# Where seven products' results are kept and which engine forms the lows and sums: one edit of a two-layer diffusion step

## The chip, the cores and the metric

The kernel runs on one core of a Trainium2 chip. The metric is the device time of one launch in microseconds (us). Three runs of the kernel before took 1937.48, 1937.67 and 1938.61 us; their median is 1937.67. One more execution was profiled, and all rows below are from it.

The core's engines run their own instruction streams and meet only at semaphores: TensorE (PE in the rows; PEld is its weight loading), VectorE (DVE), ScalarE (ACT), GpSimd (POOL) and SyncE (SP), which here does nothing but issue DMA transfers.

## The reference

640 tokens (128 of a prompt, then 512 of an image grid, 64 wide) of 1024 features pass through two layers. Layer 0 mixes tokens by an mLSTM, layer 1 by a retention. Each mixer is followed by a feed-forward network with a width-3 convolution between its two matrix products, and every sub-layer is scaled and shifted by a modulation vector that comes from a linear map of the conditioning.

```python
def conv_ffn(u, w_up, conv_w, conv_b, w_down, grid):   # D_MODEL 1024, D_FF 2816
    h = u @ w_up                                       # 1024 -> 2 x 2816
    h = dwconv3(h, conv_w, conv_b)                     # over tokens, within rows of the grid
    g, up = jnp.split(h, 2, axis=-1)
    return (jax.nn.gelu(g, approximate=True) * up) @ w_down

for i in range(DEPTH):                                 # DEPTH = 2
    sh1, sc1, g1, sh2, sc2, g2 = modulation(cond, ada_w[i], ada_b[i])   # silu(cond) @ w + b
    u = rmsnorm(x, norm_gain[i, 0]) * (1 + sc1) + sh1
    y = mlstm_mixer(u, ...) if i % 2 == 0 else retention_mixer(u, ...)
    x = x + g1 * rmsnorm(y, norm_gain[i, 1])
    u = rmsnorm(x, norm_gain[i, 2]) * (1 + sc2) + sh2
    x = x + g2 * rmsnorm(conv_ffn(u, ...), norm_gain[i, 3])
```

## The kernel before

**High and low.** All data are fp32. TensorE multiplies in a shorter format, so each operand is split into a high (a rounded copy, made by ScalarE) and a low (operand minus high, made by VectorE or GpSimd), and each product is three matmuls: high by high, high by low, low by high.

**The feed-forward network.** Its 22 tiles of 128 features are done in three parts of 6, 8 and 8 tiles (0, 1 and 2), in each of the two layers. A part first makes its tiles (gate and up projections, convolution, gelu, product, high and low of the product), then `last_down` adds the part's share of the down projection: four units of weights, and for each unit five runs, one for each chunk of 128 tokens. Five PSUM banks take the five runs, and VectorE copies them out or adds them up (L2138, L2140).

Part 0 is plain: per tile 48 matmuls for the gate and 48 for the up half (L2289), the centre tap of the convolution on ScalarE (L1338, L1340), the two side taps on VectorE straight from PSUM (L2036), gelu on ScalarE, product (L2048) and its low (L2054) on VectorE.

Parts 1 and 2 are *seven parts*, four stretches in all. The projection of a tile is seen as a 2 by 2 block product (two halves of the tokens, two halves of the features) and formed with seven block products instead of eight, each of 12 matmuls of 320 columns (L2830). They need sums of blocks of u and sums of blocks of the weights, and afterwards combinations of the seven results. The names: `p1`, `p2`, `p6`, `p7`, `q5`, `q3` and `c21` are products or what has accumulated in a bank after them; C11, C12, C21 and C22 are the four result blocks (C11 and C21 gate, C12 and C22 up).

- Sums of u, high and low (`form_sums`): once per layer, by GpSimd, during part 0: ten instructions on 128x1280 (L743 to L752), then four lows (L757); ScalarE makes the four highs (L1392). They lie in the upper halves of `y_tok` and elsewhere, and part 0's second half of the down projection needs `y_tok` again.
- Sums of weights: four per tile by GpSimd (L767, L768, L774, L777); ScalarE makes highs (L1410); VectorE makes the lows of the sums (L2063: 1024, 512 and 1024 columns); GpSimd makes the gate's low (L770) and the low of the activation (L783).
- Results: ScalarE copies banks into SBUF (`pair_mem`), VectorE combines copy and bank into SBUF (C12 at L2087, C22 at L2110, C11 at L2116); C21 stays in PSUM. ScalarE does the centre tap (L1413), VectorE the side taps (L2077), of which those of C11, C12 and C22 read SBUF; product at L2101.

TensorE's order of products for tile t is fixed in code: p6 and q5 of tile t, p1 of tile t+1, p7 of t, p2 of t+1, c21 and q3 of t. So p1 of a tile is issued in the middle of the tile before and waits for the gate's low and for the taps that last read its bank.

**The fifth modulation part** (`P_GAP`, the first third of layer 1's modulation) is a row product of 8 steps, each with 4 matmuls on 1 MB of weights (`gap_step`, L2267; loads by SP, L461), then a turn of the row into columns (`ada_turn`, L2276). Before, it runs during the first group of layer 1's retention; its loads go to places in `hT` and `row_mem`. Other parts run elsewhere with loads at L453 of the same size.

**What sets the order.** There is no planner: each engine's instructions are in the order of the code, and semaphore waits that are written out hold it back. SP issues loads in order, so a load that waits holds all loads behind it.

## Time and profile before

| | us |
|---|---|
| median of three runs | 1937.67 |
| the profiled execution | 1935.02 |
| its span in the profile | 1933.2 |
| TensorE busy | 1822.4 (94%) |
| VectorE busy | 1107.9 (57%) |
| ScalarE busy | 726.2 (38%) |
| GpSimd busy | 541.6 (28%) |

The span is what the trace covers, from the first instruction to the last. A busy time is the sum of an engine's recorded instructions; one engine's instructions can overlap by some hundredths of a microsecond. An engine's wait is put down to the instruction that came last before it went on. The granted clock is the share of TensorE's full 2.4 GHz, so 0.5 is its lower level of 1.2 GHz.

The rows by which the stretches of this kernel are found, in this execution: part 0 of layer 0 up to 482.68 us, its down projection up to 523.5; the seven parts at 523.51 to 638.12, 692.55 to 807.50, 1588.69 to 1703.70 and 1758.15 to 1872.88.

### The profile page before, as it was taken

To read this page: it belongs to the slowest core of one execution; us is meant where nothing else is said; L and a number is where in the kernel's file an instruction comes from. 1 tells how busy PE (TensorE), PEld (TensorE's weight loads), DVE (VectorE), ACT (ScalarE), POOL (GpSimd) and SP (SyncE) were. 2 spreads that over 40 slices of the span, in tenths; PEclk is the share of its full clock that TensorE was granted. 3 is DMA by queue.
4 is the path that set the end of the run, shared out by engine and by line. 5 is a ranking of instruction groups with operands and counts; after the bars stand their busy time and mean duration, and the time that the engine had idled before them with its cause. 6 is when DMAs were issued, how large, how long until landed. Compare 5 with 4: busy or idle time off the path is not lost.

```text
span 1933.2 us, 26472 instructions
## 1 busy us (share of the span) xinstructions
PE 1822.4 (94%) x10759; PEld 1619.4 (84%) x10759; DVE 1107.9 (57%) x1766; ACT 726.2 (38%) x1116; POOL 541.6 (28%) x375
## 2 busy tenths in 40 slices
PE   6999999989988998999999999999998998899888
PEld 5778987689888888878899999996788988888887
DVE  4426356677489469765243433435257739955983
ACT  4333244444255234553322222233144325533552
POOL 3101110071466156330000000000007236615632
PEclk9999999999999999999999999999999899999999
DMA  9935433712332312426222323226512222232241
GB/s 278 343 117 86 68 120 118 269 44 67 109 83 60 109 55 66 153 96 227 109 77 72 104 71 97 72 82 247 183 44 98 77 66 68 75 108 56 66 153 55
DMA packets 190661, 215.03 MB, mean 111 GB/s; under 512 B 8347, under 2 KB 157587, under 8 KB 185683
## 3 DMA queue, kind: packets, MB, share of 16 engines
q1 hardware_dynamic: 176291, 184.80, 31.3%
q0 software_dynamic: 6176, 17.90, 3.1%
q10 hardware_dynamic: 8080, 10.74, 1.7%
...
## 4 chain that ended last, share of the span: by engine, by line
PE 68%; DVE 20%; issue 5%; ACT 3%; POOL 2%; DMA 2%; SPq 0%; DVEq 0%; POOLq 0%; ACTq 0%
PE PJ L2289 16%; PE AT L2299 12%; PE PJ L2299 9%; PE PJ L2468 8%; DVE sq L2077 8%; PE PJ L2830 6%; PE PJ L2439 3%; DVE w_low L2063 2%; PE AT L2256 1%; PE AT L2671 1%; PE AT L2687 1%; PE PJ L2343 1%; DVE h_both L1603 1%; DVE sq L2101 1%; DVE uT L1586 1%
## 5 line engine op out<-in xcount | busy, mean ns | idle before, releaser
L2289 PE MATMUL PJ<-h_both,w_high 128*128 128x320 f32 x1536 | 295.0, 314 | 17.1 <-DVE sq L2036 17.1
L2289 PEld LDWEIGHTS PJ<-h_both,w_high 128*128 128x128 f32 x1536 | 244.5, 191 | 20.3 <-issue 19.3
L2830 PE MATMUL PJ<-h_both,w_high 128*128 128x320 f32 x896 | 202.6, 314 | 52.2 <-DVE sq L2077 40.5
L2077 DVE SCALAR_TENSOR_TENSOR sq<-pair_mem,cols,sq 128x127 f32<-128x127 f32 (+2 forms) x256 | 199.1, 818 | 30.6 <-ACT sq L1413 28.3
L2830 PEld LDWEIGHTS PJ<-h_both,w_high 128*128 128x128 f32 x896 | 147.9, 188 | 65.4 <-issue 61.7
L2468 PE MATMUL PJ<-w_high,h_both 128*128 128x256 f32 (+1 forms) x672 | 161.5, 330 | 0.0
L1633 DVE TENSOR_TENSOR ring_low<-ring,w_high 128x2048 fp32r<-128x2048 f32 x37 | 84.6, 2286 | 124.8 <-ACT w_high L1011 123.8
L2830 PE MATMUL PJ<-sums,w_high 128*128 128x320 f32 x640 | 141.7, 309 | 0.0
L2830 PE MATMUL PJ<-h_both,w_low 128*128 128x320 f32 x448 | 138.3, 309 | 0.0
L880 POOL TENSOR_TENSOR xT<-uT,XI 128x512 f32<-128x512 f32 x16 | 20.9, 1327 | 393.8 <-DVE uT L1916 188.8
L2468 PEld LDWEIGHTS PJ<-w_high,h_both 128*128 128x128 f32 x672 | 114.6, 190 | 19.0 <-issue 7.8
L1619 DVE TENSOR_TENSOR w_low<-ring,w_high 128x2048 fp32r<-128x2048 f32 (+1 forms) x32 | 79.0, 2470 | 66.8 <-ACT w_high L1399 61.5
L2289 PE MATMUL PJ<-h_both,ring_low 128*128 128x320 f32 x512 | 116.7, 309 | 0.0
L2299 PE MATMUL AT<-w_low,act_high 128*128 128x512 f32 x292 | 113.7, 389 | 0.0
L2299 PE MATMUL AT<-w_high,act_low 128*128 128x512 f32 x292 | 113.6, 389 | 0.0
L2299 PE MATMUL AT<-w_high,act_high 128*128 128x512 f32 x292 | 113.6, 389 | 0.0
L783 POOL TENSOR_TENSOR act_low<-sq,act_high 128x640 fp32r<-128x640 f32 x32 | 58.9, 1842 | 191.7 <-ACT act_high L1457 191.7
L2468 PE MATMUL PJ<-ring_low,h_both 128*128 128x256 f32 (+1 forms) x336 | 110.5, 329 | 0.0
L2830 PEld LDWEIGHTS PJ<-sums,w_high 128*128 128x128 f32 x640 | 107.1, 188 | 0.0
L1410 ACT ACTIVATE w_high<-ring 128x1024 fp32r<-128x1024 f32 x64 | 67.3, 1057 | 89.0 <-PE AT L2299 48.4
L2830 PE MATMUL PJ<-sums,w_low 128*128 128x320 f32 x320 | 98.8, 309 | 0.0
L770 POOL TENSOR_TENSOR w_low<-ring,w_high 128x1024 fp32r<-128x1024 f32 x32 | 80.9, 2528 | 47.1 <-ACT w_high L1410 47.0
...
## 6 DMA issues: line engine op xcount, KB each, us to landing
...
```

What stands on the lines that cost most here:

```text
L770: pool.tensor_tensor(w_low[0][:, 0:1024], ring[slot][:, 0:1024], w_high[0][:, 0:1024].bitcast(F32), ALU.subtract).then_inc(gate_low, 1)
L783: pool.tensor_tensor(act_low[:, at, :], conv[:, 1, :], act_high[:, at, :].bitcast(F32), ALU.subtract).then_inc(act_ready, 1)
L1410: a.activation(w_high[s][:, lo:hi], src, ACT.Copy).then_inc(out, 1)
L1619: v.tensor_tensor(w_low[s][:, 0:wide], ring[s][:, 0:wide], w_high[s][:, 0:wide].bitcast(F32), ALU.subtract).then_inc(l_split[s], 1)
L1633: v.tensor_tensor(ring_low[s][:, :], ring[s][:, :], w_high[s % 2][:, :].bitcast(F32), ALU.subtract).then_inc(l_split[s % 2], 1)
L2063: v.tensor_tensor(w_low[s][:, lo:hi], src, w_high[s][:, lo:hi].bitcast(F32), ALU.subtract).then_inc(out, 1)
L2077: ins = v.scalar_tensor_tensor(o, z, cols[:, col:col + 1], o, ALU.mult, ALU.add)
L2289: ins = pe.matmul(PJ[:, s, b, 0:HALF], w[:, at + k * step:at + k * step + P], x[:, k, b * HALF:(b + 1) * HALF], start=(k == 0 and n == 0), ...
L2299: ins = pe.matmul(bank, x[:, k0 + k, c * P:(c + 1) * P], w[:, at], start=(first and k == 0 and n == 0), stop=(last and k == nk - 1 and n = ...
L2439: ins = pe.matmul(PJ[:, s, b, 0:HALF], w[:, k * 256 + m * P:k * 256 + (m + 1) * P], x[:, k, b * HALF:(b + 1) * HALF], start=(k == 0 and n ...
L2468: ins = pe.matmul(out, x[:, k, c * P:(c + 1) * P], w[:, :, at] if w is w_high_both or w is low_both else w[:, at], start=(k == 0 and n == ...
L2830: ins = pe.matmul(bank, w[slot][:, cut], x[:, k, :], start=(first and k == 0 and n == 0), stop=(k == 3 and n == 2), skip_group_check=not f ...
```

## The change

Five edits go together.

1. **Results in PSUM.** C11, C12 and C22 are written to PSUM banks instead of SBUF: C12 in place in the up bank, C22 in bank AT 0, C11 in AT 1 and AT 2 in turn. `pair_mem` keeps only three copies that ScalarE makes (of p1, u2 and u3). All side taps now read PSUM. The up half's centre tap on ScalarE is two instructions instead of one, and VectorE's up taps are six instead of four, since C12 and C22 no longer lie side by side. Order of banks and waits in the down projections changes with that (`SEVEN_BANKS`, `bank_free`).
2. **All lows on VectorE.** The gate's low (128x1024) and the activation's low (128x640) go from GpSimd to VectorE. GpSimd makes only the four weight sums of a tile, at once for the whole tile, two when the third weight sum's low is done, two when the fourth's is.
3. **Sums of u on VectorE.** The ten instructions and the four lows go from GpSimd to VectorE, spread over tiles 2 to 5 of part 0 (`form_sum`, `sum_low_part`); ScalarE's highs of them come a tile later.
4. **The fifth modulation part moved.** Its eight steps run in the down projection of part 0 of layer 0: two after run 3, two after run 7, two after run 11, two after run 13 of the 20 runs, and the turn after run 16. The loads of even steps go to `pair_mem`, those of odd steps to the upper halves of `y_tok` after the last low of the sums of u. VectorE's modulation with the result and GpSimd's `write_rows(2, 0)` move along.
5. Semaphores, bank lists and tallies follow.

The core of the diff:

```diff
+        p1_copy, u2_copy, u3_copy = (pair_mem[:, n * HALF:(n + 1) * HALF] for n in range(3))
+        gap_places = ((pair_mem[:, 0:UNIT],), tuple(y_tok[:, c, WIDE:2 * WIDE] for c in range(4)))
+        SEVEN_BANKS = (PJ[:, 0, 1, :], PJ[:, 0, 0, :], AT[:, 3, :], AT[:, 1, :], AT[:, 2, :])
+        C22_BANK = AT[:, 0, 0:HALF]
+        C11_BANKS = (AT[:, 1, 0:HALF], AT[:, 2, 0:HALF])
-        GAP_STEPS = {1: (0, 1), 2: (2, 3), 3: (4, 5), 4: (6, 7)}
+        GAP_AT = {3: (0, 1), 7: (2, 3), 11: (4, 5), 13: (6, 7)}
...
             def load_gap(k):
-                if k == 2:
-                    sp.wait_ge(xs_ready, 2 * CH)
-                if k >= 4:
-                    sp.wait_ge(gap_made, k - 3)
-                sp.dma_start(gap_units[k % 4], ada_unit(P_GAP, k)).then_inc(early_more[k % 4], 16)
+                n = GAP_N + k
+                if k == 1:
+                    sp.wait_ge(usum_low, 4)
+                sp.wait_ge(early_made[n % 2], n // 2)
+                if k % 2 == 0:
+                    sp.dma_start(gap_places[0][0], ada_unit(P_GAP, k)).then_inc(early_full[0], 16)
+                else:
+                    sp.dma_start(y_tok[:, 0:4, WIDE:2 * WIDE], ada_unit(P_GAP, k).rearrange("p (c m) -> p c m", m=WIDE)
+                                 ).then_inc(early_full[1], 16)
...
# GpSimd
-            def form_sums(layer):
-            def low_product(layer, q, n0):
...
                 if q > 0:
-                    pool.wait_ge(w12_low, q)
-                link(pool.tensor_tensor(w_sum1, raw[0], raw[2], ALU.add))
+                    pool.wait_ge(w3_low, q)
+                pool.tensor_tensor(w_sum1, raw[0], raw[2], ALU.add).then_inc(w12_ready, 1)
                 pool.tensor_tensor(w_sum2, w_sum1, raw[3], ALU.add).then_inc(w12_ready, 1)
-                pool.wait_ge(gate_high, q + 1)
-                pool.tensor_tensor(w_low[0][:, 0:1024], ring[slot][:, 0:1024], w_high[0][:, 0:1024].bitcast(F32),
-                                   ALU.subtract).then_inc(gate_low, 1)
                 if q > 0:
-                    pool.wait_ge(w3_low, q)
+                    pool.wait_ge(w4_low, q)
                 pool.tensor_tensor(w_sum3, raw[2], raw[3], ALU.add).then_inc(w3_ready, 1)
                 pool.tensor_tensor(raw[2], w_sum2, raw[1], ALU.add).then_inc(w4_ready, 1)
...
# VectorE, seven_part (loop from n0 - 2 instead of n0 - 1)
-                            v.tensor_tensor(up_whole[t % 2][:, HALF:TOK], UP_BANKS[t % 2], up_whole[t % 2][:, HALF:TOK],
-                                            ALU.subtract).then_inc(c22_ready, 1)
+                            v.tensor_tensor(C22_BANK, UP_BANKS[t % 2], u3_copy, ALU.subtract).then_inc(c22_ready, 1)
+                        if before:
+                            v.wait_ge(acth_ready, tiles_done(layer, t - 1))
+                            v.tensor_tensor(act_low[:, at, :], conv[:, 1, :], act_high[:, at, :].bitcast(F32), ALU.subtract
+                                            ).then_inc(act_ready, 1)
                         if ahead:
-                            v.tensor_tensor(half, SECOND_BANK, half, ALU.add).then_inc(c11_ready, 1)
+                            v.tensor_tensor(C11_BANKS[(t + 1) % 2], SECOND_BANK, p1_copy, ALU.add).then_inc(c11_ready, 1)
+                        if t + 2 < n1:
+                            v.wait_ge(gate_high, t + 3)
+                            low(0, 0, 1024, ring[t % 2][:, 0:1024], gate_low)
...
# VectorE, part 0
                         for tile in range(2, tiles):
                             up_pair(tile, tile, tile % 2, wide=LAST_UNITS[0][1][2] * WIDE if tile == tiles - 1 else UNIT)
+                            if tile < 6:
+                                form_sum(tile - 2)
+                            if tile >= 4:
+                                sum_low_part(tile - 4)
+                        sum_low_part(2)
+                        sum_low_part(3)
...
# TensorE, last_down
                             down_run(part, n, c).then_inc(run_done, 1)
+                            if part == 0 and layer == 0:
+                                for k in GAP_AT.get(CH * n + c, ()):
+                                    early_step(GAP_N + k, P_GAP, k)
+                                if n == 3 and c == 1:
+                                    ada_turn(P_GAP)
# TensorE, seven_part
                             if t >= 2:
-                                pe.wait_ge(c12_ready, t - 1)
+                                pe.wait_ge(up_taps, t - 1)
                             product(UP_BANKS[t % 2], 0, 1536, sum_high[0], sum_low[0], True).then_inc(q5_full, 1)
```

How the edits move instructions, at three places. First VectorE within a seven part, from the combination for C22 to the six side taps of the gate. Before (the lows here are those of the third weight sum; `pair_mem` is SBUF, AT and PJ are PSUM):

```order
L2110 TENSOR_TENSOR pair_mem<-PJ,pair_mem 128x320 [waits u3_out,q5_full]
L2116 TENSOR_TENSOR pair_mem<-PJ,pair_mem 128x320 [waits p1_out,p2_full]
L2063 TENSOR_TENSOR w_low1<-pair_mem,w_high 128x512 [waits w3_high]
L2077 SCALAR_TENSOR_TENSOR sq<-pair_mem,cols,sq 128x127 [waits gate_conv]
L2077 SCALAR_TENSOR_TENSOR sq<-pair_mem,cols,sq 128x3x63
L2077 SCALAR_TENSOR_TENSOR sq<-PJ,cols,sq 128x5x63
L2077 SCALAR_TENSOR_TENSOR sq<-pair_mem,cols,sq 128x127 [waits dve_own]
L2077 SCALAR_TENSOR_TENSOR sq<-pair_mem,cols,sq 128x3x63
L2077 SCALAR_TENSOR_TENSOR sq<-PJ,cols,sq 128x5x63
```

After, at the same place:

```order
L2104 TENSOR_TENSOR AT<-AT,pair_mem 128x320 [waits u3_out,q5_full]
L2108 TENSOR_TENSOR act_low<-sq,act_high 128x640 [waits acth_ready]
L2115 TENSOR_TENSOR AT<-PJ,pair_mem 128x320 [waits p1_out,p2_full]
L2057 TENSOR_TENSOR w_low1<-pair_mem,w_high 128x512 [waits w3_high]
L2057 TENSOR_TENSOR w_low0<-ring0,w_high 128x1024 [waits gate_high]
L2071 SCALAR_TENSOR_TENSOR sq<-AT,cols,sq 128x127 [waits gate_conv]
L2071 SCALAR_TENSOR_TENSOR sq<-AT,cols,sq 128x3x63
L2071 SCALAR_TENSOR_TENSOR sq<-PJ,cols,sq 128x5x63
L2071 SCALAR_TENSOR_TENSOR sq<-AT,cols,sq 128x127 [waits dve_own]
L2071 SCALAR_TENSOR_TENSOR sq<-AT,cols,sq 128x3x63
L2071 SCALAR_TENSOR_TENSOR sq<-PJ,cols,sq 128x5x63
```

The activation's low has come in behind the combination for C22, the gate's low of a later tile (`gate_high`) behind the low of the third weight sum, and the taps read only PSUM.

Second VectorE at the start of the first seven part, behind the five bank copies of the down projection (L2138 before, L2140 after). Before:

```order
L2138 COPY xT<-PJ 128x512 [waits run_done] x2
L2138 COPY xT<-AT 128x512 [waits run_done] x3
L2063 TENSOR_TENSOR w_low0<-ada_mem,w_high 128x1024 [waits w12_high]
L2116 TENSOR_TENSOR pair_mem<-PJ,pair_mem 128x320 [waits p1_out,p2_full]
L2063 TENSOR_TENSOR w_low1<-pair_mem,w_high 128x512 [waits w3_high]
L2063 TENSOR_TENSOR w_low1<-ring0,w_high 128x1024 [waits w4_high]
```

After:

```order
L2140 COPY xT<-PJ 128x512 [waits run_done] x2
L2140 COPY xT<-AT 128x512 [waits run_done] x3
L2057 TENSOR_TENSOR w_low0<-ring0,w_high 128x1024 [waits gate_high]
L2057 TENSOR_TENSOR w_low0<-ada_mem,w_high 128x1024 [waits w12_high]
L2115 TENSOR_TENSOR AT<-PJ,pair_mem 128x320 [waits bank_read,p1_out,p2_full]
L2057 TENSOR_TENSOR w_low1<-pair_mem,w_high 128x512 [waits w3_high]
```

The gate's low of the part's first tile stands behind the copies now; before, GpSimd made it (L770).

Third SP's queue in part 0 of layer 0, from the loads of the down projection's first unit to the first load of the seven part. Before:

```order
L660 DMA ring0<-in_ffn_w_down 128x2x512 [waits l_split0]
L660 DMA ring0<-in_ffn_w_down 128x2x512
L660 DMA ring1<-in_ffn_w_down 128x512 [waits l_split1]
L660 DMA ring1<-in_ffn_w_down 128x512
L660 DMA ring0<-in_ffn_w_down 128x2x512 [waits l_split0]
L660 DMA ring0<-in_ffn_w_down 128x2x512
L660 DMA ring1<-in_ffn_w_down 128x512 [waits l_split1]
L660 DMA ring1<-in_ffn_w_down 128x512
L632 DMA ring0<-in_ffn_w_up 128x8x128 [waits l_split0]
```

After:

```order
L461 DMA pair_mem<-in_ada_w 128x2048 [waits early_made0]
L663 DMA ring0<-in_ffn_w_down 128x2x512 [waits l_split0]
L663 DMA ring0<-in_ffn_w_down 128x2x512
L663 DMA ring1<-in_ffn_w_down 128x512 [waits l_split1]
L663 DMA ring1<-in_ffn_w_down 128x512
L463 DMA xT<-in_ada_w 128x4x512 [waits early_made1,usum_low]
L461 DMA pair_mem<-in_ada_w 128x2048 [waits early_made0]
L463 DMA xT<-in_ada_w 128x4x512 [waits early_made1]
L663 DMA ring0<-in_ffn_w_down 128x2x512 [waits l_split0]
L663 DMA ring0<-in_ffn_w_down 128x2x512
L663 DMA ring1<-in_ffn_w_down 128x512 [waits l_split1]
L663 DMA ring1<-in_ffn_w_down 128x512
```

The modulation loads (`in_ada_w`) have come in: the first ahead of the units' loads, three between the second and the third unit's, of which the second load waits for the last low of the sums of u (`usum_low`); four more stand behind the fourth unit's, ahead of the loads of the next part.

## Rows read from the trace of the kernel before

**Rows 1.** The page, part 1: busy time, share of span, instructions of each engine.
```profile
PE 1822.4 (94%) x10759; PEld 1619.4 (84%) x10759; DVE 1107.9 (57%) x1766; ACT 726.2 (38%) x1116; POOL 541.6 (28%) x375
```

**Rows 2.** Waits of TensorE: waited for, us in total, times, longest us.
```profile
PE PJ L2830 <- DVE sq L2077: 40.5, 24, 1.8
PE PJ L2289 <- DVE sq L2036: 17.1, 2, 8.5
PE PJ L2830 <- ACT pair_mem L1460: 9.4, 24, 1.5
...
PE AT L2267 <- DMA hT<-in_ada_w: 1.4, 1, 1.4
```

**Rows 3.** Windows, four seven-part stretches: length, busy (instructions) by engine, clock, DMA.
```profile
523.51:638.12 114.61, 101.75 (x673) 98.53 (x673) 102.25 (x129) 61.47 (x92) 70.94 (x42) 1.00 0.27 77
...
sum 459.30, PE 407.05 PEld 394.17 DVE 411.00 ACT 245.93 POOL 283.91; mean PE 101.76 PEld 98.54 DVE 102.75 ACT 61.48 POOL 70.98
```

**Rows 4.** Chain of waits: start us, us, what, how many.
```profile
482.68 10.91 PE AT L2299 x48
...
531.08 7.32 PE PJ L2830 x48
...
940.08 7.04 PE PJ L2289 x48
```

**Rows 5.** VectorE by line and shape, 523.51 to 638.12: busy, mean | idle.
```profile
L2077 DVE SCALAR_TENSOR_TENSOR sq<-pair_mem,cols,sq 128x127 f32<-128x127 f32 x29 | 21.3, 733 | 7.8 <-ACT sq L1413 7.3
...
L2077 DVE SCALAR_TENSOR_TENSOR sq<-pair_mem,cols,sq 128x504 f32<-128x504 f32 x14 | 10.3, 736 | 0.0
...
L2087 DVE TENSOR_TENSOR pair_mem<-AT,pair_mem 128x320 f32<-128x320 f32 x4 | 1.9, 476 | 0.0
```

**Rows 6.** Lines 2077 and 2063 over the span: ns min/median/max.
```profile
L2077 DVE SCALAR_TENSOR_TENSOR sq<-pair_mem,cols,sq x256: 337/731/2569, 539.1 to 1878.5; 128x127 f32<-128x127 f32 x128
...
L2063 DVE TENSOR_TENSOR w_low<-pair_mem,w_high x32: 746/1112/1586, 527.5 to 1859.3; 128x512 fp32r<-128x512 f32 x32
```

**Rows 7.** Line 2036 on VectorE, 400 to 840: busy us, mean ns.
```profile
L2036 DVE SCALAR_TENSOR_TENSOR sq<-PJ,cols,sq 128x127 f32<-128x127 f32 x20 | 7.0, 348 | 18.0 <-ACT sq L1340 12.9 <-ACT sq L1338 4.7
```

**Rows 8.** VectorE in order of time: start us, us, line, operation [idle before].
```profile
431.82 3.49 DVE L2054 TENSOR_TENSOR act_low<-sq,act_high 128x640 fp32r<-128x640 f32 x1
...
483.63 2.29 DVE L2036 SCALAR_TENSOR_TENSOR sq<-PJ,cols,sq 128x127 f32<-128x127 f32 x6 [3.04 <-ACT sq L1340]
485.95 0.83 DVE L2048 TENSOR_TENSOR sq<-sq 128x640 f32<-128x640 f32 x1
486.69 1.22 DVE L1619 TENSOR_TENSOR w_low<-ring,w_high 128x1024 fp32r<-128x1024 f32 x1
487.83 0.82 DVE L2054 TENSOR_TENSOR act_low<-sq,act_high 128x640 fp32r<-128x640 f32 x1
...
523.54 0.69 DVE L2138 COPY xT<-AT 128x512 f32<-128x512 f32 x1 [0.67 <-PE AT L2299]
```

**Rows 9.** GpSimd in order of time, beside VectorE's 431.82.
```profile
429.89 4.74 POOL L752 TENSOR_TENSOR xT<-xT,h_both 128x1280 f32<-128x1280 f32 x1
```

**Rows 10.** GpSimd by line, whole span: busy us, mean ns | idle before.
```profile
L767 POOL TENSOR_TENSOR ada_mem<-ring 128x512 f32<-128x512 f32 x32 | 50.6, 1580 | 83.6 <-issue 44.9 <-DVE w_low L2063 24.2 <-DMA ring<-in_ffn_w_up 14.5
...
L768 POOL TENSOR_TENSOR ada_mem<-ada_mem,ring 128x512 f32<-128x512 f32 x32 | 42.7, 1335 | 2.5
```

**Rows 11.** Windows: plain part of layer 0, slow clock in it, behind 866.5.
```profile
414.89:482.68 67.79, 59.26 (x386) 59.02 (x386) 53.30 (x70) 26.09 (x28) 28.27 (x9) 0.92 0.24 70
437.50:443.50 6.00, 5.84 (x22) 5.87 (x23) 4.35 (x9) 4.55 (x5) 0.00 (x0) 0.52 0.01 1
866.50:869.90 3.40, 3.35 (x16) 3.12 (x17) 3.02 (x8) 0.91 (x1) 0.00 (x0) 0.51 1.02 316
```

**Rows 12.** TensorE in order of time, start of the third window above.
```profile
866.55 2.06 PE L2314 MATMUL AT<-common,xT 128*128 128x128 f32 x8 [2.77 <-DVE h_both L1603]
```

**Rows 13.** Line 453 (modulation loads): microseconds from issue to landing.
```profile
DMA to landing us min/median/max: 4.7/6.1/8.1
```

240 lines of the change are left out of this document (117 added, 123 removed).

## The prediction, made before the changed kernel was run

> **What bounds the kernel now.** I read the page's busy shares first. TensorE works 94% of the span [rows 1], so the most that this change can win lies in the remaining 6%, and its instructions stay the same: seven products of 12 matmuls per tile, the plain tiles, the down projections and the eight modulation steps are issued before and after. Next I read what TensorE waits for [rows 2]. Of four lines there, two are the FFN's own: 40.5 us in 24 waits of the seven-product loop for VectorE's taps (the first product of a tile needs a bank that the taps of an earlier tile must have read), 9.4 us of the same loop for ScalarE's copies, and 17.1 us in two waits of the plain part for VectorE, 8.5 us in each layer. Third come the four seven-part stretches by windows [rows 3]: together 459.30 us, 114.8 each, with TensorE busy 101.8, VectorE 102.75, ScalarE 61.5 and GpSimd 71.0 of it. So these stretches run at VectorE's pace, about 14.65 us a tile, while TensorE needs 7 x 1.83 = 12.81 (48 matmuls, four products, in 7.32 us [rows 4]).
>
> Why VectorE is so slow there is the fourth reading. Its side taps of 127 columns take 733 ns on average [rows 5], yet 337 at best [rows 6], and the same size read from PSUM takes 348 in the plain part [rows 7]. A low of 640 columns takes 3.49 us while GpSimd is in a sum, and 0.82 when GpSimd is idle [rows 8, 9]. Both engines stretch each other when VectorE reads two SBUF tensors; reads of PSUM escape it.
>
> **The seven parts.** VectorE's tile after the change, from undisturbed rows of the back-to-back stretch in [rows 8]: each instruction starts about 0.08 before the end of the one before. Six taps from PSUM take 2.29, twice (4.58); the product 0.74 (485.95 to 486.69); lows of 1024 columns 1.14 (486.69 to 487.83), three of them now (3.42); the low of 512 0.75 - 0.08 = 0.67 [rows 6]; the activation's low 0.82 - 0.08 = 0.74; three 320-wide combinations at 0.476 - 0.08 [rows 5], 1.2. That is 11.35 us (12.6 without the overlap), under TensorE's 12.81. GpSimd keeps four weight sums of 1.34 to 1.58 us [rows 10], 5.7 us a tile instead of 71.0/8 = 8.9. The order of the releases matters: the first two sums wait for the low of the third weight sum, after which VectorE reads PSUM for six taps, and the other two wait for the fourth's low, followed again by taps. So I let the sums cost VectorE nothing and TensorE bound the steady state. ScalarE gets one instruction more a tile (the up half's convolution in two pieces), 0.67 us by the stretch's average of 61.47 for 92 [rows 3], 5 us where it is idle for 53.
>
> Two waits stay at the ends. At the start, the gate's low of the first tile stood ready on GpSimd, and it now stands on VectorE behind the five bank copies of the down projection: the last copy 0.69 (523.54 [rows 8]), the low 1.22, handovers 0.3, so 2.2 us. At the end the last combination waits for ScalarE's copy, 1.7 at most, as its longest of 1.5 [rows 2] with a handover. 102.5 + 2.2 + 1.7 = 106.4 against 114.8: 8.4 each, **-33.7** for four. TensorE's clock after such a wait: after 2.77 us without work [rows 12] it was granted 0.51, near the 1.2 GHz level, for 3.4 us [rows 11], 1.7 us lost; waits up to 1.8 in the seven parts left it at 1.00 [rows 2, 3]. 2.2 lies nearer to 1.8, so I take nothing, and keep 4 x 1.7 = 6.8 as the end of the range.
>
> The Trainium skill ("VectorE: DVE Perf Modes", section on the TRN2 errata) has a rule against this edit: an instruction that reads PSUM pays a fixed 120 cycles where one from SBUF pays 58, about 65 ns more, and its rules for authors advise a copy to SBUF ahead of many operations. Ten taps a tile change their source, so by that rule, as an estimate, VectorE's tile would grow by 0.65, to 11.9, and the partly VectorE-bound rival below would cost 28 x 0.54, 15 us more. The rows disagree with it: 348 ns from PSUM against 337 from SBUF, 0.1 us for ten.
>
> **Part 0.** From its third tile on, the plain part of layer 0 spans 67.79 us [rows 11]; its eight projections there, gate and up of four tiles, need 8 x 7.04 = 56.3 [rows 4]. The 11.5 between are one wait of 8.5 [rows 2] and 6.0 us at a granted clock of 0.52 behind it [rows 11], 2.9 lost. The wait comes from VectorE's lows, 3.5 instead of 0.82 while GpSimd forms sums of u, one of them in 4.74 [rows 9]. With GpSimd empty there, VectorE saves 2.7 on each of five lows, 13, and takes on sums of 1280 columns: from 0.82 for 640 and 1.22 for 1024, 1.49 each, nine of them before the last product ends, 13.4. It was busy 53.3 of 67.8 and so stays near 53 of 56.3: tight, but each tile of 14.1 has only three sums, 4.5 us, and they stand behind its own taps. **-11.5** twice, **-23**. (If half of it stays: +11, kept for the range.)
>
> **The fifth modulation part.** Its 32 matmuls and the turn cost the same in both places. In the old one a load made TensorE wait 1.4 [rows 2]; that goes. In the new one, the load of step 1 overwrites the sums of u and so waits on SP for the last of their lows. Let t0 be the end of part 0's last product, 482.68. TensorE does four runs of the down projection, 10.91 [rows 4], and step 0, 0.9, and reaches step 1 at t0 + 11.8. VectorE's low of the last tile ended at 488.65 [rows 8], t0 + 6.0; behind it come two sums and three lows of 1.49, 7.45, with handovers t0 + 14. Only then SP issues 1 MB, whose like landed in 4.7 to 8.1, 6.1 in the middle [rows 13]: t0 + 20.1. TensorE waits 8.3 (6.9 to 10.3), then runs at the half clock as after part 0's 8.5, 2.9 more. Queued behind on SP are loads 2 and 3 and the unit of weights for run 10; that is 7 runs, 19 us, away, and it takes a landing of about 8 and two splits of 2 us, so nobody waits. Step 6 is issued 2 runs, 5.4, after step 4 frees its place: 0.7. Net 8.3 + 2.9 + 0.7 - 1.4 = **+10.5**. From below it could be -1.4, if the low came earlier; from above about +16.
>
> **Sum.** -33.7 - 23 + 10.5 = -46.2 on the profiled execution's 1935.02 (span 1933.2): 1888.8. The median of the runs is 2.65 above that execution, so 1891.5, rounded **1891**.
>
> **The rivals.**
> *VectorE still sets the pace in part.* In before it was busy 12.84 a tile, and undisturbed rows make about 9.9 (six gate taps 2.29, four up taps 2 x (0.34 + 0.74) [rows 5, 6], lows 3.2, product 0.8, combinations 1.4), so 2.9 of GpSimd's 8.9, a third, fell in its way. A third of 5.7 is 1.9: 13.25; with the idle time before the taps, 7.3 a stretch [rows 5], 0.9 a tile, 14.15. A stretch has seven such periods behind its start, so the gain is 4 x 7 x 0.5 = 14 instead of 33.7: about 1911 (1897 to 1925 for 13.7 to 14.65). For it: it is the present rate of clashes. Against it: most taps no longer read two SBUF tensors, and before the gate's taps stand two lows that fill the idle time.
> *Slower: the sums clash with the lows.* If GpSimd's sums ran beside VectorE's lows, four a tile, rather than beside its taps, 70% of the 5.7 us would lie in its way: 11.35 + 0.9 + 4.0 = 16.2 a tile, 4 x 7 x 1.55 = +43, with -23 and +10.5 a time near 1968. It decides from 15.1 a tile, where 28 x 0.45 eats the other terms. The whole 5.7 would be 18. For it: 3.49 against 0.82 shows how hard such a clash is. Against it: six of 21 instructions a tile read two SBUF tensors, where 12 of 17 did.
> *The modulation costs more*: the load for run 10 comes late, or each odd step waits for its load (two more waits of 8): about 1907.
> *It costs nothing*, the load in the place of the sums landing in time: 1881. It needs the lows 8 us earlier than counted.
>
> **Numbers.** Forecast 0.55 (1884 to 1898 by itself: TensorE's clock at the starts above, the end waits below), VectorE in part 0.25, the clash 0.08, costlier modulation 0.07, free modulation 0.05. 1880 to 1916 leaves out the clash, the upper third of VectorE's case and little else, about 0.18. A measurement of this kernel can tell 0.2%, 3.9 us, from no change. Only the clash goes above that: slower 0.08; its way there and the worst of the second case give 0.03 within; faster 0.89.
>
> **What would show it.** In the profile after: the wait of the seven products for VectorE's taps gone or under 5 us; the four stretches about 106 each with TensorE over 95% busy; side taps of 127 columns near 350 ns; no wait near 8.5 in part 0, and its clock at 1.00; one wait of 7 to 10 us for a modulation load in layer 0's first down projection, a clock near 0.5 behind it. I am wrong if the stretches stay above 110 (then VectorE's lows must be well over 1.2 us, beside GpSimd), if VectorE's sums of 1280 take far over 1.5 and part 0 keeps its wait, or if that load isn't waited for.

## The result, and the profile after

| | before | after |
|---|---|---|
| median of the runs, us | 1937.72 (4 runs, 1937.48 to 1938.61) | 1878.43 (4 runs, 1877.57 to 1880.79) |
| the profiled execution, us | 1935.02 | 1878.58 |
| span, us | 1933.2 | 1876.7 |

The ratio is 0.9698 (95% interval 0.9685 to 0.9710): 3% faster. The forecast was 1891, from 1880 to 1916; the time lies 1.6 us below that range, 12.6 below the forecast.

Where the 56.5 us of the span went, by TensorE's stages in both traces (each from the stage's first matmul to the next stage's first; the seven parts from the end of the down projection ahead of them):

| stage | before | after | difference | forecast |
|---|---|---|---|---|
| up to the third tile of part 0, layer 0 | 414.9 | 416.5 | +1.6 | 0 |
| part 0, layer 0, from there on | 67.6 | 56.3 | -11.3 | -11.5 |
| its down projection, now with the modulation | 40.8 | 58.6 | +17.7 | +20.3 (11.9 and the steps' 8.4) |
| four seven parts | 459.3 | 422.5 | -36.9 | -33.7 |
| first group of layer 1's retention, modulation gone | 150.1 | 140.3 | -9.8 | -9.8 (1.4 and the steps' 8.4) |
| layer 1's out-projection | 53.3 | 46.5 | -6.8 | 0 |
| part 0, layer 1 | 67.5 | 56.3 | -11.1 | -11.5 |

All other stages agree within 0.1 us. (The 8.4 is 9.8 less the 1.4 of [rows 2]; the forecast's own sum needed no figure for it, as the steps stand in both places. So that the retention's row agrees is no test of the forecast.)

First the page's busy shares, which answer to [rows 1]: TensorE's share has grown from 94 to 97% at the same number of matmuls, and GpSimd's busy time has fallen from 541.6 to 328.1.

```profile
PE 1816.5 (97%) x10759; PEld 1624.0 (87%) x10759; DVE 1072.0 (57%) x1922; ACT 739.1 (39%) x1148; POOL 328.1 (17%) x283
```

The waits of TensorE, which answer to [rows 2] (us in total, times, longest):

```profile
PE AT L2317 <- DVE h_both L1569: 7.9, 11, 2.8
PE PJ L2836 <- ACT pair_mem L1422: 7.7, 4, 1.9
PE PJ L2270 <- DMA xT<-in_ada_w: 7.1, 2, 6.8
...
PE PJ L2836 <- DVE w_low L2057: 4.1, 2, 2.1
PE PJ L2836 <- issue: 3.9, 2, 2.0
PE AT L2270 <- DMA hT<-in_ada_w: 1.7, 1, 1.7
```

The 40.5 us for VectorE's taps and the 17.1 in part 0 are gone altogether. What is left in the seven parts is four waits at the ends (7.7 for ScalarE's copy, 1.9 each) and four at the starts (4.1 and 3.9, 2.0 each; "issue" stands for the same first product in the two parts where the trace finds no releaser). The new wait of 6.8 for a modulation load is the one forecast.

The four stretches by windows, as in [rows 3], measured from the end of the down projection ahead:

```profile
531.35:635.81 104.46, 100.52 (x673) 100.16 (x673) 92.28 (x160) 64.34 (x99) 44.92 (x28) 0.98 0.30 91
690.24:796.20 105.96, 102.06 (x674) 101.70 (x673) 92.28 (x160) 64.35 (x99) 46.70 (x30) 0.97 0.31 90
...
sum 422.48, PE 406.71 PEld 405.25 DVE 369.90 ACT 257.47 POOL 181.34; mean PE 101.68 PEld 101.31 DVE 92.47 ACT 64.37 POOL 45.34
```

VectorE is busy 92.5 us of a stretch instead of 102.75, although it does 160 instructions instead of 129, and GpSimd 45.3 instead of 71.0. TensorE's granted clock is 0.97 or 0.98 now instead of 1.00: its lower level has come in for some microseconds.

VectorE in the first stretch by line and shape, as in [rows 5] (busy us, mean ns | idle before):

```profile
L2057 DVE TENSOR_TENSOR w_low<-ring,w_high 128x1024 fp32r<-128x1024 f32 x16 | 20.5, 1290 | 0.5
L2071 DVE SCALAR_TENSOR_TENSOR sq<-AT,cols,sq 128x189 f32<-128x189 f32 x24 | 9.7, 405 | 0.0
...
L2071 DVE SCALAR_TENSOR_TENSOR sq<-AT,cols,sq 128x127 f32<-128x127 f32 x24 | 8.4, 350 | 3.8 <-ACT sq L1372 2.9
...
L2095 DVE TENSOR_TENSOR sq<-sq 128x640 f32<-128x640 f32 x7 | 7.1, 1012 | 0.2
L2108 DVE TENSOR_TENSOR act_low<-sq,act_high 128x640 fp32r<-128x640 f32 x7 | 5.7, 816 | 0.0
```

A side tap of 127 columns takes 350 ns where it took 733 [rows 5], the activation's low 816 ns. The Trainium skill says the same of the cause: its page "GPSIMD Engine Reference", section Key points, has GpSimd share its SBUF interfaces with VectorE and lists VectorE instructions with two SBUF inputs among those that contend. The trace agrees for the taps; of the instructions that still read two SBUF tensors only the product (L2095, 1012 against 830 undisturbed [rows 8]) and some lows (1290 against 1214) still meet GpSimd. The 120-cycle rule of the Trainium skill's page "VectorE: DVE Perf Modes" (section on the TRN2 errata) would put such a tap, as an estimate, at 337 + 65 = 402 ns; the measured 350 decides.

### The profile page after: what moved, and what is told of

Read it like the earlier page. It is cut to its first block, busy times and chain, and to the rows that moved or that the text cites. A ratio compares the mean times of both kernels' runs of the same rounds, so it can differ in the third digit from the quotient of the medians.

```text
span 1876.7 us, 26601 instructions
## 1 busy us (share of the span) xinstructions
PE 1816.5 (97%) x10759; PEld 1624.0 (87%) x10759; DVE 1072.0 (57%) x1922; ACT 739.1 (39%) x1148; POOL 328.1 (17%) x283
## 4 chain that ended last, share of the span: by engine, by line
PE 84%; DVE 8%; issue 2%; ACT 2%; DMA 2%; POOL 1%; SPq 0%; ACTq 0%; DVEq 0%; POOLq 0%
PE PJ L2292 18%; PE PJ L2836 18%; PE PJ L2302 11%; PE PJ L2471 9%; PE AT L2302 9%; PE AT L2836 3%; PE PJ L2442 3%; PE AT L2346 2%; PE AT L2666 1%; PE AT L2270 1%; PE AT L2682 1%; PE PJ L2346 1%; DVE h_both L1569 1%; DVE uT L1552 1%; PE AT L2679 1%
## 5 line engine op out<-in xcount | busy, mean ns | idle before, releaser
L2292 PEld LDWEIGHTS PJ<-h_both,w_high 128*128 128x128 f32 x1536 | 240.9, 188 | 2.8 <-issue 1.7
L2836 PEld LDWEIGHTS PJ<-h_both,w_high 128*128 128x128 f32 x896 | 157.3, 197 | 18.3 <-issue 18.3
L743 POOL TENSOR_TENSOR ada_mem<-ring 128x512 f32<-128x512 f32 x32 | 68.8, 2151 | 500.5 <-DMA ring<-in_ffn_w_up 205.4
L2836 PE MATMUL PJ<-h_both,w_low 128*128 128x320 f32 x448 | 143.1, 319 | 0.0
L1369 ACT ACTIVATE w_high<-ring 128x1024 fp32r<-128x1024 f32 x64 | 67.7, 1063 | 98.0 <-PE PJ L2836 40.5
L1585 DVE TENSOR_TENSOR w_low<-ring,w_high 128x2048 fp32r<-128x2048 f32 (+1 forms) x32 | 69.5, 2171 | 61.6 <-ACT w_high L1358 56.3
L2071 DVE SCALAR_TENSOR_TENSOR sq<-AT,cols,sq 128x127 f32<-128x127 f32 (+2 forms) x256 | 96.1, 417 | 14.3 <-ACT sq L1372 10.6
L2302 PE MATMUL AT<-w_high,act_high 128*128 128x512 f32 x228 | 89.1, 391 | 0.0
L2302 PE MATMUL AT<-w_high,act_low 128*128 128x512 f32 x228 | 88.8, 389 | 0.0
L2302 PE MATMUL AT<-w_low,act_high 128*128 128x512 f32 x228 | 88.8, 389 | 0.0
L2836 PEld LDWEIGHTS PJ<-h_both,w_low 128*128 128x128 f32 x448 | 88.4, 197 | 0.0
```

The lines of the kernel that those rows point to most:

```text
L743: pool.tensor_tensor(w_sum1, raw[0], raw[2], ALU.add).then_inc(w12_ready, 1)
L1369: a.activation(w_high[s][:, lo:hi], src, ACT.Copy).then_inc(out, 1)
L1585: v.tensor_tensor(w_low[s][:, 0:wide], ring[s][:, 0:wide], w_high[s][:, 0:wide].bitcast(F32), ALU.subtract).then_inc(l_split[s], 1)
L2071: ins = v.scalar_tensor_tensor(o, z, cols[:, col:col + 1], o, ALU.mult, ALU.add)
L2292: ins = pe.matmul(PJ[:, s, b, 0:HALF], w[:, at + k * step:at + k * step + P], x[:, k, b * HALF:(b + 1) * HALF], start=(k == 0 and n == 0), ...
L2302: ins = pe.matmul(bank, x[:, k0 + k, c * P:(c + 1) * P], w[:, at], start=(first and k == 0 and n == 0), stop=(last and k == nk - 1 and n = ...
```

## The experiments

Two theories stood against each other, with a third question. **Theory:** the gain of the FFN comes from VectorE no longer reading two SBUF tensors beside GpSimd, above all in the taps. **Rival:** it comes from relieving GpSimd (its lows and sums), and where the results lie doesn't matter. **Open:** why layer 1's out-projection, which no edit seemed to touch, became 6.8 us shorter, and what the waits at the seven parts' ends cost. Every run was timed beside the kernel before, whose median on these chips was 1936.6 to 1938.0 with single runs from 1933 to 1949; so differences of a microsecond or two are read from the stages of the traces.

**The modulation back in its old place.** All edits on the fifth modulation part are undone, among them GpSimd's writes:

```diff
-                            if part == 0 and layer == 0:
-                                for k in GAP_AT.get(CH * n + c, ()):
...
-                                    early_step(GAP_N + k, P_GAP, k)
...
+                        for k in GAP_STEPS.get(c, ()) if led else ():
+                            gap_step(k)
...
-                    pool.wait_ge(factor_ready, 5)          # GpSimd, behind the seven parts of layer 0
-                    write_rows(2, 0, post_a[:, 0, :, :])
+                    pool.wait_ge(factor_ready, 5)          # GpSimd, behind layer 1's retention
+                    write_rows(2, 0, post_a[:, 0, :, :])
```

> The changed kernel, but with the fifth modulation part in its old place (layer 1's retention). The first down projection took 17.7 us longer in the changed kernel than before, the first retention group 9.8 less and layer 1's out-projection 6.8 less. Theory (the move itself costs 17.7 and gives back 9.8; the 6.8 in the out-projection, one load of the sixth modulation part that landed in time, has nothing to do with it): about 1870.5 us, 8 less than the changed kernel's 1878.4, with the out-projection as short as in the changed kernel. Rival (the 6.8 came from the move, since loads stand in another order): the out-projection is long again with a wait of about 4.7 us for a load, and the time is about 1877.

Measured: 1877.45 us (1872.43 to 1880.23), ratio 0.9682 (0.9659 to 0.9705). The first down projection is 40.8 again, the retention group 10.1 longer, and the out-projection is 53.7 again, with the wait. The rival's time holds; its reason, the order of the loads, does not, as the next rows show. TensorE's steps of the sixth modulation part there (start, us, operation [idle before]):

```profile
1300.63 1.06 PE L2266 MATMUL AT<-turn,silu_c 128*32 128x512 f32 x8
...
1304.58 1.04 PE L2266 MATMUL AT<-turn,silu_c 128*2 128x512 f32 x8
...
1314.01 1.88 PE L2266 MATMUL AT<-turn,silu_c 128*2 128x512 f32 x8 [5.45 <-DMA turn<-in_ada_w]
```

GpSimd's queue in the same kernel (DMA issues; in brackets the time that it waited before, and for what):

```profile
1286.51 1.87 POOL L689 DMA_DIRECT2D rows_dram<-post_a  x2 [19.33 <-issue]
1302.59 0.57 POOL L696 DMA_DIRECT2D sqsum<-rows_dram  x1 [14.22 <-DMA rows_dram<-post_a]
...
1303.70 1.07 POOL L696 DMA_DIRECT2D row_mem<-rows_dram  x2
```

And in the changed kernel, from the same point of the program on:

```profile
1295.17 0.60 POOL L699 DMA_DIRECT2D sqsum<-rows_dram  x1 [19.30 <-issue]
...
1296.30 1.08 POOL L699 DMA_DIRECT2D row_mem<-rows_dram  x2
```

With the old place, GpSimd issues two writes of post factors at 1286.51, waits 14.2 us until they have landed, and only then issues four broadcast reads of 256 KB, which now run beside the turn loads on which TensorE waits. In the changed kernel the writes were made long before, and the reads go out 16 us earlier against the first turn load (SP issued it at 1285.96 in the one and at 1294.65 in the other). So what shortened the out-projection is `write_rows(2, 0)`, which moved along with the modulation. The load that TensorE waits for is the third turn load, issued behind the first step. In the kernel before, where it goes out at 1331.39 among these reads and a read of 2.5 MB of the saved x, and in the changed kernel, where the reads have landed before it goes out, it takes:

```profile
DMA to landing us min/median/max: 11.5/11.5/11.5
```

```profile
DMA to landing us min/median/max: 6.9/6.9/6.9
```

**That write alone.** The kernel before, with one move:

```diff
+                    pool.wait_ge(factor_ready, 5)
+                    write_rows(2, 0, post_a[:, 0, :, :])
                     pool.wait_ge(state_out, 64 * A_HEADS + 32 * B_HEADS)
                     pool.wait_ge(o_full, CH * A_HEADS + B_HEADS)
-                    pool.wait_ge(factor_ready, 5)
-                    write_rows(2, 0, post_a[:, 0, :, :])
```

> The kernel before, with one edit: GpSimd issues the two writes of the post factors (write_rows(2, 0)) ahead of its two waits for the end of layer 1's retention, instead of behind them. Theory (in the kernel before, these writes took 12.8 us to land, and only then the four broadcast reads of 256 KB were issued, into the time in which the modulation's turn loads and the 2.5 MB of the saved x were under way; the move took the writes out of there, and that is the 6.8 us that layer 1's out-projection gained): the reads are issued some 15 us earlier, no wait for a turn load, out-projection 46.5 us instead of 53.3, time 6 to 7 us below the kernel before (ratio 0.9965). Rival (the order of SP's loads or the counts of the modulation's steps made the difference): wait of 4.7 us stays, time unchanged.

Measured: 1933.31 us (1932.14 to 1939.90), ratio 0.9988 (0.9973 to 1.0003), which by itself is no measurable change. TensorE's steps in the out-projection:

```profile
1339.79 1.04 PE L2256 MATMUL AT<-turn,silu_c 128*2 128x512 f32 x8
...
1343.95 1.04 PE L2256 MATMUL AT<-turn,silu_c 128*2 128x512 f32 x8 [0.18 <-DMA turn<-in_ada_w]
```

The wait is 0.18 instead of 4.70, and the out-projection takes 46.5 instead of 53.3, as the theory said. But the part of the retention ahead of it became 6.3 us longer, with a new wait of TensorE that the kernel before doesn't have:

```profile
PE AT L2684 <- DVE Sst L1943: 3.6, 1, 3.6
```

At the new place the writes run while the retention's last states are loaded: these two loads, issued 1.6 and 2.0 us behind the second write, take 9.5 and 10.2 us to land instead of 2.2 and 2.1. That the writes hold them up fits, but no run separates it. The lower clock comes with this wait and makes up most of the rest of the 6.3. So the cause of the 6.8 is shown, and the gain is there only where the writes have a quiet time, as behind layer 0's seven parts.

**Sums of u by GpSimd again.**

```diff
-                            if tile < 6:
-                                form_sum(tile - 2)         # VectorE
...
+                    form_sums(0)                           # GpSimd, ten instructions and four lows, in both layers
```

> The changed kernel, but the sums of u and their lows are formed by GpSimd again. Theory (GpSimd's sums stretch VectorE's lows in part 0): the wait of about 8.5 us for VectorE's taps and the slow clock behind it (2.9) come back in both layers, +11.4 each, while in layer 0 the modulation's second load is issued earlier or later with GpSimd's last low; together 1890 to 1901. The activation's lows of part 0 take about 3.5 us again while GpSimd is in a sum. Rival (part 0's gain comes from another order on ScalarE or VectorE): no wait over 2 us in part 0, about 1878.

Measured: 1900.00 us (1897.20 to 1903.03), ratio 0.9799 (0.9775 to 0.9823). Part 0 takes 67.5 again in both layers instead of 56.3. The wait of TensorE, and VectorE's activation lows beside GpSimd:

```profile
PE PJ L2316 <- DVE sq L2027: 17.1, 2, 8.5
```

```profile
433.93 3.49 DVE L2045 TENSOR_TENSOR act_low<-sq,act_high 128x640 fp32r<-128x640 f32 x1
...
446.46 3.61 DVE L2045 TENSOR_TENSOR act_low<-sq,act_high 128x640 fp32r<-128x640 f32 x1
...
489.80 0.82 DVE L2045 TENSOR_TENSOR act_low<-sq,act_high 128x640 fp32r<-128x640 f32 x1
```

The theory holds for part 0: 3.49 and 3.61 us beside a sum, 0.82 alone, in the same places as before [rows 8].

**Results back in SBUF, lows still on VectorE.**

```diff
-                            v.tensor_tensor(C22_BANK, UP_BANKS[t % 2], u3_copy, ALU.subtract).then_inc(c22_ready, 1)
+                            v.tensor_tensor(up_whole[t % 2][:, HALF:TOK], UP_BANKS[t % 2], up_whole[t % 2][:, HALF:TOK],
+                                            ALU.subtract).then_inc(c22_ready, 1)
...
-                            g = C11_BANKS[t % 2]
+                            g = gate_half[t % 2]           # likewise C12, and ScalarE's copies
```

> The changed kernel, but the combinations C11, C12 and C22 are written to SBUF and the side taps read them there, as before; the lows stay on VectorE. Theory (reading two SBUF tensors beside GpSimd's weight sums is what stretches VectorE): VectorE has about 11.2 us a tile undisturbed, and a third to two thirds of GpSimd's 5.7 us fall in its way, 13.1 to 15 us a tile against TensorE's 12.3; side taps of 127 columns take 450 to 700 ns on average; stretches of 107 to 118, time 1885 to 1925. Rival (it was enough to take the lows and the sums of u from GpSimd): taps near 350 ns, stretches as in the changed kernel, 1878.

Measured: 1939.95 us (1933.52 to 1942.00), ratio 0.9994 (0.9976 to 1.0012): the whole gain is gone. Part 0 keeps its 56.3 us; the four stretches sum to 483.4, 60.9 more than in the changed kernel. Banks and waits go back with the results. The second stretch by windows, VectorE's taps in the first, and two waits of the second:

```profile
709.00:829.80 120.80, 105.82 (x674) 103.26 (x673) 110.75 (x144) 61.25 (x92) 47.98 (x30) 0.96 0.26 74
```

```profile
L2065 DVE SCALAR_TENSOR_TENSOR sq<-pair_mem,cols,sq 128x127 f32<-128x127 f32 x29 | 21.0, 725 | 2.5 <-ACT sq L1369 2.0
L2065 DVE SCALAR_TENSOR_TENSOR sq<-pair_mem,cols,sq 128x504 f32<-128x504 f32 x14 | 16.6, 1184 | 0.0
L2065 DVE SCALAR_TENSOR_TENSOR sq<-pair_mem,cols,sq 128x189 f32<-128x189 f32 x15 | 11.6, 775 | 0.0
```

```profile
ACT sq L1369 <- DVE pair_mem L2075: 15.9, 7, 3.2
PE PJ L2828 <- ACT pair_mem L1416: 11.3, 7, 1.9
```

The taps take 725 ns for 127 columns and 1184 for 504, and VectorE is busy 110.8 of 120.8 us, 13.8 a tile. The averages mix two cases, and the trace tells them apart: over all four stretches a tap of 127 columns that reads `pair_mem` takes 939 ns when a GpSimd instruction runs at the same time (72 of them) and 350 when none does (56). In the changed kernel the same tap from AT takes 350 in both cases. The rival is refuted. The theory was right on the mechanism and too low on the time (1925 at most): VectorE's 13.8 us a tile are within what it priced, but a tile takes 15.2. What makes up the rest is read from the waits and was not tested: TensorE waits for ScalarE's copy (11.3, where the kernel before has 9.4 in all four stretches), and ScalarE's convolution for VectorE's late combination (15.9, but 26.4 in the second stretch of the kernel before). Taking the lows from GpSimd without moving the results makes the stretches longer than before, 119 to 122 against 114.8, since VectorE has more to do and still meets the sums.

**Lows by GpSimd, results in PSUM.**

```diff
-                        if t + 2 < n1:
-                            v.wait_ge(gate_high, t + 3)
-                            low(0, 0, 1024, ring[t % 2][:, 0:1024], gate_low)
+                pool.wait_ge(gate_high, q + 1)             # GpSimd, in weight_sums, and low_product likewise
+                pool.tensor_tensor(w_low[0][:, 0:1024], ring[slot][:, 0:1024], w_high[0][:, 0:1024].bitcast(F32),
+                                   ALU.subtract).then_inc(gate_low, 1)
```

> The changed kernel, but in the seven parts the gate's low (128x1024) and the activation's low (128x640) are made by GpSimd again; results stay in PSUM. Theory (it is the taps' reading of PSUM that frees VectorE, so GpSimd's additional 4 to 5 us a tile lengthen only VectorE's lows and product): TensorE still sets the pace, the four stretches stay at 101 to 107 us, and the wait of 2 us at their start goes, since GpSimd makes the first gate low early: 1868 to 1880. Rival (the lows' place is what counts): stretches of 110 to 115, 1895 to 1915.

Measured: 1894.95 us (1891.54 to 1895.98), ratio 0.9769 (0.9747 to 0.9791): between the two, at the foot of the rival's range. TensorE's waits in the first stretch:

```profile
540.74 0.56 PE L2842 MATMUL PJ<-h_both,w_high 128*128 128x320 f32 x2 [3.63 <-POOL w_low L747]
```

```profile
598.45 0.53 PE L2842 MATMUL PJ<-h_both,w_high 128*128 128x320 f32 x2 [0.17 <-ACT pair_mem L1436]
```

As the theory says, the wait at the start is gone and the taps stay at 348 ns; a tile takes 12.82 us (from 598.45 to 611.27, the same wait a tile later) against 12.32. What it missed is the second tile: its gate low comes behind two sums on GpSimd that wait for the first tile's lows, 3.63 us, with the half clock behind. So the stretches are 109 to 110. The four stretches sum to 437.4 against 422.5, so with the results in PSUM the lows' move is worth 15 us; with the results in SBUF the stretches with it are 24 us longer than the kernel before (483.4 against 459.3).

**The waits that the changed kernel has left.** Three runs each remove one; the first two are single moves in the changed kernel.

```diff
 # ScalarE, last tile of a seven part: the copy of u3 ahead of the activation's high
-                        if before:
+                        if before and t != n1 - 1:
                             act_high_of()
                         if here:
...
                             a.activation(u3_copy, GATE_BANKS[t % 2], ACT.Copy).then_inc(u3_out, 1)
+                        if t == n1 - 1:
+                            act_high_of()
```

> The changed kernel, but in the last tile of a seven part ScalarE makes its copy of u3 ahead of the high of the activation, which waits for VectorE's product. Theory (the 1.9 us wait at each part's end, with 1.5 to 1.7 us of half clock behind it, is this order on ScalarE): wait below 1 us in each of the four stretches, clock 1.00 behind it, 2.5 to 3 us less a stretch, time 1867 to 1871. Rival (the copy waits for the high of the down weights or its product): wait stays at 1.5 to 2, time 1875 to 1879.

Measured: 1867.44 us (1866.28 to 1870.75), ratio 0.9645 (0.9620 to 0.9669). ScalarE at the end of the first stretch, first in the changed kernel, then here (L1417 is the high, the next line the copy of u3):

```profile
627.12 1.92 ACT L1358 ACTIVATE w_high<-ring 128x2048 fp32r<-128x2048 f32 x1
629.49 0.74 ACT L1417 ACTIVATE act_high<-sq 128x640 fp32r<-128x640 f32 x1 [0.45 <-DVE sq L2095]
630.13 0.42 ACT L1422 ACTIVATE pair_mem<-PJ 128x320 f32<-128x320 f32 x1
```

```profile
627.56 1.92 ACT L1358 ACTIVATE w_high<-ring 128x2048 fp32r<-128x2048 f32 x1
629.38 0.42 ACT L1425 ACTIVATE pair_mem<-PJ 128x320 f32<-128x320 f32 x1
629.93 0.74 ACT L1417 ACTIVATE act_high<-sq 128x640 fp32r<-128x640 f32 x1
```

```profile
PE PJ L2841 <- ACT pair_mem L1425: 2.9, 4, 0.7
PE PJ L2841 <- DVE AT L2109: 2.5, 4, 0.6
```

The wait falls from 1.93 to 0.72 (what is left is the high of the down weights, L1358, ahead of the copy), and the granted clock is 1.00 behind all four. Theory confirmed for the wait and its clock. The four stretches sum to 412.1, 2.6 less each, as expected, but two things that the theory did not have are in this: a new wait of 0.6 for VectorE's combination at each end, and the lower clock behind the starts, which came once instead of three times.

```diff
 # VectorE, in the seven part
-                        if t + 2 < n1:
+                        if n0 <= t + 1 and t + 2 < n1:
...
# VectorE, fourth unit of a down projection
                                     v.tensor_tensor(y, bank, y, ALU.add).then_inc(bank_read, 1)
+                                if n == 3 and c == 2 and part < 2:
+                                    q = sevens(layer, part + 1)[0]
+                                    v.wait_ge(gate_high, q + 1)
+                                    v.tensor_tensor(w_low[0][:, 0:1024], ring[q % 2][:, 0:1024],
+                                                    w_high[0][:, 0:1024].bitcast(F32), ALU.subtract).then_inc(gate_low, 1)
```

> The changed kernel, but VectorE makes the gate's low of a seven part's first tile behind the third of the five bank copies instead of behind all five. Theory (the 2.0 us wait at each stretch's start is that low behind the copies): no wait over 0.5 us at the starts, 2 us less a stretch and up to 1.5 more where the clock fell behind it (three of four stretches in the profiled execution), time 1865 to 1871. Rival (the first product then waits for a bank of the down projection instead): wait of about 2 us stays, named after a bank copy, 1878.

Measured: 1861.39 us (1858.89 to 1862.88), ratio 0.9609 (0.9585 to 0.9633): below the expected range. The four waits at the starts are gone, the stretches are 100.7, 102.2, 100.7 and 102.2. The slow clock behind the end wait came in two of the four, where the changed kernel had it in all; these two falls that did not come, 1.5 us each, make up most of what the time lies below the range, and the edit doesn't touch that wait.

```diff
 # SP: the odd modulation loads go to the last two tiles' places of the activation
-                if k == 1:
-                    sp.wait_ge(usum_low, 4)
-                    sp.dma_start(y_tok[:, 0:4, WIDE:2 * WIDE], ...).then_inc(early_full[1], 16)
+                    for b, sem_of in enumerate((early_full[1], gap_full)):
+                        sp.dma_start(gap_odd[b], ada_unit(P_GAP, k)[:, b * UNIT // 2:(b + 1) * UNIT // 2]).then_inc(sem_of, 16)
```

> The changed kernel, but the odd modulation loads go to the last two tiles' places of the activation (unused in part 0), so that they don't wait for the sums of u, and the first of them is issued with load 0. Theory (the first down projection is 17.7 us longer than before, of which 6.8 are the wait for the load behind the sums, 0.3 that for step 7, and 3.5 the half clock behind it): no wait at step 1, clock 1.00, first down projection 48 to 49.5 us instead of 58.6, time 1868 to 1870. Rival (the load waits for bandwidth, not for its place; or the next pair is late in its stead): a wait of 3 to 7 us moves to steps 2 and 3 after run 7, time 1873 to 1878.

Measured: 1869.29 us (1868.43 to 1870.34), ratio 0.9651 (0.9628 to 0.9674). The time is as the theory has it, but not for its reason: the first down projection fell only from 58.6 to 54.3. The odd loads also come as two halves. Another 3.1 are the seven parts, where the slow clock came less often, and 1.4 stand ahead of part 0. The wait at step 1 is gone, and the rival's new wait has come, though not at steps 2 and 3 but at the third unit's weights, which are loaded behind them:

```profile
PE PJ L2309 <- DVE w_low L1590: 2.3, 1, 2.3
```

The prediction had counted on nobody waiting there, with 19 us in hand; here loads 2 and 3 and four weight loads were issued together at 483.5 to 487.4, and run 10 could have begun at 496.2. So a second version put the third unit's weights ahead of loads 2 and 3 and ran the steps behind runs 3, 9, 12 and 14:

> As the one with other places for the odd modulation loads, and besides the weights of the down projection's third unit are loaded ahead of modulation loads 2 and 3, and the steps run behind runs 3, 9, 12 and 14 instead of 3, 7, 11 and 13. Theory (what was left of the cost there was the third unit's weights behind two modulation loads: a wait of 2.3 us and half clock behind it, 1.8): no wait over 0.5 us in the first down projection but for the last steps' 0.3, its length 49 to 50.5 us against 54.4, time some 4 to 5 us below the run with other places (1869.3), 1863 to 1866. Rival (steps 2 and 3 now wait for their loads, which come behind the weights): a wait of 2 to 4 us behind run 9, time 1868 to 1871.

Measured: 1867.66 us (1863.61 to 1869.34), ratio 0.9635 (0.9613 to 0.9657). The wait is gone and the down projection takes 50.2 us, as expected, and the rival's wait did not come. The time is above the expected 1863 to 1866 and shows little of the gain, since the stretches of its profiled execution sum to 422.5, where those of the run ahead sum to 419.4: the slow clock came seven times in them instead of five.

**All four together.**

> The changed kernel with the edits of four runs together: other places for the odd modulation loads, the third unit's weights ahead of loads 2 and 3 with later steps, ScalarE's copy of u3 first in the last tile, the first gate's low behind the third bank copy. Theory (four separate waits on TensorE's path): the gains add up. By the phases: first down projection -8 to -9, the end waits -1.2 and their half clock -1.6 in each of four stretches, the start waits -2.0 and their half clock -1.5 in three of four: 1878.4 - 8.5 - 11 - 12.5 = 1846, between 1843 and 1850, each stretch about 99.5. Rival (a removed wait exposes another one behind it, as VectorE's combinations at the starts): a stretch stays at 101 to 102.5, time 1851 to 1858.

Measured: 1847.91 us (1847.31 to 1848.60), ratio 0.9540 (0.9523 to 0.9557), the fastest kernel of the study and 30.5 us below the changed one, inside the expected range. Its waits, and two stages by windows (length, busy by engine, clock):

```profile
PE PJ L2853 <- ACT pair_mem L1430: 2.9, 4, 0.7
PE PJ L2853 <- DVE AT L2114: 2.5, 4, 0.6
```

```profile
470.00:521.00 51.00, 50.76 (x257) 36.10 (x256) 23.32 (x31) 11.34 (x11) 4.10 (x4) 1.00 0.54 175
...
675.50:776.00 100.50, 99.15 (x672) 98.41 (x671) 89.79 (x155) 64.24 (x99) 46.61 (x30) 1.00 0.30 84
```

The stretches take 101.0, 100.4, 100.4 and 100.4 us and the clock stays at 1.00. 672 matmuls at 0.1467 would be 98.6. The expected 99.5 a stretch was missed by the waits of 0.7 and 0.6 at the ends, of which the theory had left out the second; the sum of the gains holds.

## Why the prediction was wrong

**The mechanism was right.** Both waits for VectorE went, the stretches came to 104.5 to 106.1 (forecast 106.4), part 0 to 56.3 in both layers with the clock at 1.00, the one wait for a modulation load came at step 1 of layer 0's first down projection (6.77 us, just under the forecast 8.3, 6.9 to 10.3), with the lower clock behind it. The direction, the order of sizes of every FFN term, and the rivals' order held. The clash of GpSimd's sums with VectorE's lows, the slower case, came only in small: 38 of the 96 lows of 1024 columns ran beside a sum and took 1341 ns on average, the others 1215. The time lies nearest to the rival in which the modulation costs nothing (1881), but that is luck: its condition, a load that lands in time, did not hold. The case in which VectorE sets the pace in part is what the run with results in SBUF shows, and there it costs more than that case had priced.

**The step that failed is the fifth modulation part, "Net 8.3 + 2.9 + 0.7 - 1.4 = +10.5".** Its net is 17.7 - 9.8 - 6.8 = +1.1 us. Of the 9.4 between them and the forecast, 6.8 is the out-projection of layer 1: the sum counted the part's matmuls and SP's loads but not the two small writes that GpSimd issues with its result, nor what stood behind them on GpSimd's queue, four reads of 256 KB that had collided with the turn loads. The row was there to be seen in the trace of before, and the prediction didn't read it: a wait of 4.7 us for a turn load in the out-projection, and 12.8 us of GpSimd for the landing of those writes just ahead of it.

```profile
1342.89 1.89 PE L2256 MATMUL AT<-turn,silu_c 128*2 128x512 f32 x8 [4.70 <-DMA turn<-in_ada_w]
```

```profile
1316.15 1.87 POOL L686 DMA_DIRECT2D rows_dram<-post_a  x2 [19.34 <-issue]
1330.83 0.57 POOL L693 DMA_DIRECT2D sqsum<-rows_dram  x1 [12.81 <-DMA rows_dram<-post_a]
```

The other 2.6 is the new place being cheaper: SP issued the load 0.5 us earlier than counted and it landed in 5.2 instead of 6.1 (1.5 less wait), the later steps waited 0.3 instead of 0.7, and the clock took 1.6 instead of 2.9 (it was at 0.5 up to 494.80 us, and TensorE worked in that from 491.63 on). Against that, steps and turn cost 0.6 more than in the old place, where the prediction had them equal.

**Second, the step from the profiled execution to the median.** The prediction added 2.65 us, since the kernel before ran that much longer in its timed runs than under the profiler. The changed kernel did not (1878.58 against 1878.43): 2.8 us of the miss. What made the profiled execution of before faster was not tried.

**Third, TensorE's tile was mis-sized, 12.81 us, and the clock at nothing; the two nearly cancelled.** The 12.81 came from a piece of 48 matmuls in 7.32 [rows 4] that begins behind a wait and runs to the end of its last record; the row of the same 48 matmuls back to back, 7.04, stood beside it. 7 x 1.76 = 12.32 gives 98.6 a stretch instead of 102.5. Against that, the waits of 2.0 at the starts and 1.93 at the ends were followed by the lower clock in seven of eight cases, which the prediction had put at nothing because 2.2 lay nearer to the 1.8 that had left the clock alone. Two matmuls behind the first stretch's start wait, where the clock stayed at 1.00, and behind the second's (start us, us):

```profile
534.03 0.46 PE L2836 MATMUL PJ<-h_both,w_high 128*128 128x320 f32 x2
```

```profile
692.37 0.53 PE L2836 MATMUL PJ<-h_both,w_high 128*128 128x320 f32 x2 [1.96 <-issue]
...
692.96 0.74 PE L2836 MATMUL PJ<-h_both,w_high 128*128 128x320 f32 x2
```

Two matmuls take 0.74 in the second, 0.46 at full clock. It costs 1.5 us each time (the first 36 matmuls take 6.9 us with it and 5.35 without); in the profiled execution it came behind all four end waits and behind three of the four start waits. So 4 x 3.9 = 15.7 us less for the tiles and 7 x 1.53 = 10.7 more for the clock, and with 0.4 a stretch of small gaps that is about the 3.2 by which the seven parts are better than forecast. That this term came so near is luck.

**Small ones.** Part 0 gave 22.4 of 23. The 1.6 us ahead of part 0 is a wait of 1.7 for a load in layer 0's out-projection; it is there in some of the runs and not in others (0.2 and 0.7 in two of them), so it is not put down to the change. In the traces the miss is then 9.4 + 3.2 - 0.6 - 1.6 = 10.4 us, and with the 2.8 of the second point, less 0.5 of rounding, it makes the 12.6 within 0.1. One reading of the prediction's first paragraph is off without effect on the sum: it says that two of the four lines of [rows 2] are the FFN's own and then lists three.
